# A two-block transformer kernel: the feed-forward computed in rows, activations stationary, 128 tokens rounded and 32 in plain fp32

## The chip, the cores and the metric

The kernel runs on the eight cores of one Trainium2 chip, in one launch. Each core computes 32 of the 256 tokens of the output; what its tokens depend on in the first block it computes itself. The metric is the device time of the slowest core, in microseconds (us).

## The reference

Two transformer blocks on 256 tokens of width 2048, all in fp32. The change touches the feed-forward of the first block, which has 5632 hidden units:

```python
u = rms_norm(h, norm2_g[l])
gate, up = jnp.split(u @ w_gate_up[l], 2, axis=-1)
h = h + (jax.nn.silu(gate) * up) @ w_down[l]
```

Around it stand, before: an RMS norm, one projection, dilated attention beside an RWKV-7 time mixing, and the output projection; after: the final norm, and a second block (a projection, a convolution group and windowed attention, an output projection, and an expert layer, `peer`, that picks 128 rows each of two tables per token and so gathers 64 transfers of 1 MB on each core).

## The kernel before

All activations lie transposed, features on the 128 partitions and tokens along the free side: `xT` is 16 tiles of 256 tokens. The second block needs only the last 160 tokens (`LATE`, `N1` = 160) of the first block's output projection and feed-forward: 128 tokens of attention window and the core's own 32 (`OWN`).

Every weight matrix is cut into units of 512 KB, 128 partitions of 1024 floats (`SLOT`), that are 8 tiles of 128x128: one output tile by 8 tiles of the inner dimension. The stages (line 68) are qkv, z, out, gu, down, in2, out2 and wq; "gu" has 176 units (44 hidden tiles, for each two units of gate and two of up), "down" has 96 (16 output tiles of 6 units, of which the sixth is half a unit, `unit_width`).

**The path of a unit.** SP fetches unit g (`fetch`, line 639) into one of 8 raw slots (`RAW2`), as soon as the unit that lay there is split. ACT makes the rounded high part in fp32r (`convert`, line 1359) into one of 6 slots (`W2`), which must have been used by PE (`w_used`). The low part, raw minus high, is made in turn by POOL (`split`, line 680, even units) and DVE (line 1736, odd units). PE waits for it (`wait_split`) and multiplies. A product in near-fp32 is high by high, high by low and low by high; the activations are split in the same way (`uh`, `ul`; for the hidden values `gh`, `gl`).

**PE in gu and down.** `pair_unit` (line 800) holds the weights stationary, 128x128 at a time, and moves the activations: 320 columns (high and low of 160 tokens) over the high weights (line 809), then 160 columns over the low weights (line 811), 8 times per unit. The results are tiles of features by tokens, in two halves of a PSUM bank. Per hidden tile n (line 2032) DVE adds the halves of the gate sums (`add_halves`, line 1729), scales them by the root of the token norm, ACT applies Silu, DVE adds and scales the up sums, multiplies, and ACT and DVE make the high and low parts of the product. In down, DVE adds each tile to `xT` (lines 2077 and 2079), and ACT and DVE go on with the squares and gains of the next norms, tile by tile, one tile behind PE (lines 1601 to 1613).

**Before gu** PE waits for `u_ready`, which line 1720 (`low_x`) raises tile by tile for the low parts of the normed activations.

**After down** the matmuls are plain fp32 on raw weights, with the activations stationary: `rows_unit` (line 1156) puts 64 or 32 tokens on as many columns of the array and moves 512 weights, two or four such products in column groups side by side (line 1164); `turn_rows` (line 1177, matmul at line 1182) turns the rows back into tiles of features. SP fetches these units into the 8 raw slots and into the freed slots of high and low parts, 20 units in all. Line 864 (qkv, the values) is the one rounded product before the change that has the activations stationary and moves 512 weights. `sub_scores` (line 1296, matmul at line 1303) computes 8 small plain products of 32 tokens by 128 keys in four column groups.

## Time and profile before

| | before |
|---|---|
| runs, us | 1563.73, 1572.05, 1629.1 (median 1572.05) |
| profiled execution, us | 1563.62 |
| its span (slowest core, core 1), us | 1561.7 |
| spans of the eight cores, us | 1544.2 to 1561.7 |
| granted TensorE clock, mean of a core | 0.955 to 0.965 |
| PE busy (matmuls) | 1379.7 us, 88% |
| DVE, ACT, POOL busy | 892.5, 682.8, 708.3 us |
| DMA moved | 348.38 MB, mean 223 GB/s |

PE is TensorE's matmul queue, PEld its weight loads, DVE is VectorE, ACT is ScalarE, POOL is GpSimd, SP issues the weight transfers. L809 is line 809 of the kernel. Matmuls are pipelined: one takes about 0.17 us longer from start to end than its columns, so what one costs in a row of many is the distance from start to start. A plain fp32 matmul appears as two records. Busy times are of the slowest core.

### The profile page before, as it was taken

What the parts mean: (1) busy time and instruction counts of PE and PEld (TensorE: products, weight loads), DVE (VectorE), ACT (ScalarE), POOL (GpSimd) and SP (SyncE); (2) the same over time, 40 slices, a digit from 0 to 9 for tenths busy, and PEclk for the clock granted to TensorE, in tenths of its full rate; (3) what the DMA queues carried; (4) which work ended last, traced back from release to release, by engine and by line L of the source; (5) the groups of instructions that cost most, each with busy time, mean ns of one, the idle gap of its engine ahead of it and who ended that gap; (6) DMA issues with size and microseconds to landing.
All of it is one profiled execution on the core that took longest, in us unless ns stands there. A gap on an engine that the chain in (4) does not pass through costs nothing.

```text
span 1561.7 us, 25912 instructions; the slowest of 8 cores (1544.2 to 1561.7 us)
## 1 busy us (share of the span) xinstructions
PE 1379.7 (88%) x10712; PEld 1123.3 (72%) x10712; DVE 892.5 (57%) x1369; ACT 682.8 (44%) x1100; POOL 708.3 (45%) x397
## 2 busy tenths in 40 slices
PE   5999999988788798999999999999997787387778
PEld 4887887877777788999999999999982322122222
DVE  5541677767445787766666666677663431533334
ACT  5434665655533355555555555555541221210000
POOL 2457654421566454655555555667750000232230
PEclk9999999989999989999999999999999896689999
DMA  7667544432000467777777777767789999499997
GB/s 236 207 197 194 182 143 123 142 113 82 16 17 16 142 193 243 268 251 257 249 257 255 248 261 242 253 224 248 264 265 331 329 336 343 161 337 341 332 340 288
DMA packets 91590, 348.38 MB, mean 223 GB/s; under 512 B 10272, under 2 KB 14512, under 8 KB 83152
## 3 DMA queue, kind: packets, MB, share of 16 engines
q1 hardware_dynamic: 76368, 272.24, 52.6%
q0 software_dynamic: 11936, 72.11, 14.1%
q10 hardware_dynamic: 3168, 2.36, 0.6%
q8 instruction: 85, 1.39, 0.4%
q14 instruction: 33, 0.27, 0.1%
HBM read 345.62 MB, written 1.05 MB: 222 GB/s over the span
## 4 chain that ended last, share of the span: by engine, by line
PE 59%; DMA 20%; DVE 13%; ACT 2%; POOL 2%; issue 2%; SPq 0%; ACTq 0%; DVEq 0%; POOLq 0%
PE ps L809 29%; PE ps L811 12%; DMA arena<-v,raw 10%; PE ps L796 4%; PE ps L1060 3%; DMA under_w<-w_in 3%; DVE wl L1739 2%; PE ps L864 2%; POOL wl L684 2%; DMA under_w<-w_wq 2%; PE ps L1336 2%; DMA arena<-w_in 1%; DMA arena<-w_wq 1%; DMA xT<-x 1%; DMA raw<-w_out 1%
## 5 line engine op out<-in xcount | busy, mean ns | idle before, releaser
L809 PE MATMUL ps<-uhl,wh 128*128 128x320 f32 (+2 forms) x1488 | 414.7, 360 | 31.3 <-DVE uhl L1720 22.7
L684 POOL TENSOR_TENSOR wl<-raw,wh 128x1024 fp32r<-128x1024 f32 x123 | 303.4, 2473 | 301.7 <-ACT wh L1366 300.6
L811 PE MATMUL ps<-uhl,wl 128*128 128x160 f32 (+2 forms) x1488 | 362.8, 244 | 0.0
L809 PEld LDWEIGHTS ps<-uhl,wh 128*128 128x128 f32 x1488 | 285.7, 192 | 40.5 <-issue 21.1
L1366 ACT ACTIVATE wh<-raw 128x1024 fp32r<-128x1024 f32 x226 | 230.2, 1040 | 186.9 <-PE ps L811 96.1
L811 PEld LDWEIGHTS ps<-uhl,wl 128*128 128x128 f32 x1488 | 290.3, 195 | 0.3 <-issue 0.2
L1739 DVE TENSOR_TENSOR wl<-raw,wh 128x1024 fp32r<-128x1024 f32 (+1 forms) x103 | 179.0, 1742 | 33.4 <-ACT wh L1366 33.4
L684 POOL TENSOR_TENSOR wl<-arena,wh 128x1024 fp32r<-128x1024 f32 x45 | 113.1, 2518 | 78.3 <-ACT wh L1366 78.3
L2288 DVE SCALAR_TENSOR_TENSOR arena<-arena,ps 128x2048 f32<-128x2048 f32 x32 | 73.2, 2288 | 127.2 <-DMA arena<-v,raw 127.2
L809 PE MATMUL ps<-uhl,more_w 128*128 128x320 f32 x464 | 123.1, 349 | 0.0
L809 PE MATMUL ps<-ghl,wh 128*128 128x320 f32 x448 | 119.7, 353 | 2.4 <-DVE wl L1739 2.4
L1336 PE MATMUL ps<-arena,xT 128*32 128x512 f32 x256 | 121.4, 619 | 0.3 <-ACT xT L1684 0.3
L1729 DVE TENSOR_REDUCE ps<-ps 128x160 f32<-128x320 f32 (+1 forms) x98 | 48.9, 499 | 119.0 <-PE ps L811 118.5
L1366 ACT ACTIVATE wh<-arena 128x1024 fp32r<-128x1024 f32 x90 | 89.9, 1017 | 51.0 <-PE ps L811 51.0
L811 PE MATMUL ps<-uhl,more_w 128*128 128x160 f32 x464 | 108.8, 234 | 0.0
L811 PE MATMUL ps<-ghl,wl 128*128 128x160 f32 x448 | 106.7, 238 | 0.0
L796 PE MATMUL ps<-uhl,wh 128*128 128x256 f32 x544 | 105.8, 296 | 0.0
L1739 DVE TENSOR_TENSOR wl<-arena,wh 128x1024 fp32r<-128x1024 f32 (+1 forms) x45 | 89.5, 1992 | 8.7 <-ACT wh L1366 8.7
L796 PEld LDWEIGHTS ps<-uhl,wh 128*128 128x128 f32 x544 | 89.4, 201 | 4.5 <-issue 3.8
L1328 PE MATMUL ps<-uhl 128*128 128x512 f32 x128 | 40.0, 436 | 58.2 <-DVE arena L2288 54.4
L811 PEld LDWEIGHTS ps<-uhl,more_w 128*128 128x128 f32 x464 | 88.4, 190 | 0.0
L809 PEld LDWEIGHTS ps<-ghl,wh 128*128 128x128 f32 x448 | 85.6, 191 | 2.6 <-DVE wl L1739 2.6
(397 smaller groups left out, 2581.9 us busy)
## 6 DMA issues: line engine op xcount, KB each, us to landing
raw<-w_gu SPq DMA_DIRECT2D x88, 512.0 KB, 4.7
arena<-w_gu SPq DMA_DIRECT2D x88, 512.0 KB, 4.6
raw<-w_z SPq DMA_DIRECT2D x54, 512.0 KB, 4.5
raw<-w_qkv SPq DMA_DIRECT2D x48, 512.0 KB, 4.8
raw<-w_out SPq DMA_DIRECT2D x40, 512.0 KB, 4.5
raw<-w_down SPq DMA_DIRECT2D x40, 512.0 KB, 4.8
arena<-w_down SPq DMA_DIRECT2D x40, 512.0 KB, 4.9
under_w<-w_in SPq DMA_DIRECT2D x10, 1024.0 KB, 21.8
```

What stands on the lines that cost most here:

```text
L684: pool.tensor_tensor(w_lo(g)[:, 0:width], raw_of(g)[:, 0:width], w_hi(g)[:, 0:width].bitcast(F32), ALU.subtract).then_inc(lo_by["pool"], 1)
L796: ins = pe.matmul(out, w[:, at], x(c), start=first and c == n == 0, stop=last and c == UKT - 1 and n == 2)
L809: pe.matmul(bank(b)[:, at:at + 2 * n].rearrange("p (n t) -> p n t", n=2), w_hi(g)[:, tile_c], pair[:, :, k0 + c, cols], start=first and c ...
L811: ins = pe.matmul(bank(b)[:, at:at + n], w_lo(g)[:, tile_c], pair[:, 0, k0 + c, cols], start=False, stop=last and c == kt - 1, skip_group_ ...
L864: ins = pe.matmul(bank(4 + 2 * half + t).rearrange("p (n t) -> p n t", n=2), x[:, 4 * n + c, t * P:(t + 1) * P], w[:, g % RING:g % RING + ...
L1060: ins = pe.matmul(bank(at + 4 * g)[hp:hp + HD, k * CH:(k + 1) * CH], Bf[a][hp:hp + HD, k, :], rhs, start=True, stop=True)
L1328: ins = pe.matmul(bank(b), SEL[:, t, :], XN_T[:, b * 512:(b + 1) * 512], start=True, stop=True)
L1336: ins = pe.matmul(bank(4 + b)[0:OWN, :], COEF[:, t, :], VROWS[:, t % NROWS, b * 512:(b + 1) * 512], start=t == 0, stop=t == OWN - 1)
L1366: act.activation(w_hi(g)[:, 0:width], raw_of(g)[:, 0:width], ACT.Copy).then_inc(hi_ready, 1)
L1729: return dve.tensor_reduce(out, bank(b)[:, 0:2 * n].rearrange("p (n t) -> p t n", n=2), AX, ALU.add)
L1739: dve.tensor_tensor(w_lo(g)[:, 0:width], raw_of(g)[:, 0:width], w_hi(g)[:, 0:width].bitcast(F32), ALU.subtract).then_inc(lo_by["dve"], 1)
L2288: dve.scalar_tensor_tensor(out=row, in0=row, scalar=1.0, in1=ps[:, 0:4, :].rearrange("p b n -> p (b n)"), op0=ALU.mult, op1=ALU.mult, accu ...
```

## The change

The eight 128x128 tiles of a unit are no longer eight inner tiles of one output tile but four output tiles by two inner tiles. `row_source` fetches them out of four stored units, in four pieces of 1 KB a partition. `four_tiles` takes two such units. For each inner tile the activations of the first 128 of the 160 tokens are stationary, and 4 x 128 weights move: high by high, low by high, high by low. The last 32 tokens are computed in plain fp32 from the raw weights, for each inner tile four products of 32 stationary columns and 128 moving ones, in the four column groups; these follow each unit, and only then is the unit free (`w_used`), the raw slot too. So SP waits for `w_used` where it waited for the split, also for the first eight units of in2.

The results are rows: 128 tokens by 512 features, and 32 tokens by 4 x 128 features beside them. Gate and up of four hidden tiles make a pair of blocks (16 units, 11 pairs); Silu, scaling by token (now a factor per partition, `rstd_by_token`) and the product are made on rows, once per pair. Five transposes on PE (`turn_rows_back`) turn the product back, four units into the next pair, and ACT and DVE take high and low parts from there. Down has four blocks of 22 units; a block is copied out by ACT, turned, and added to `xT` four tiles at once. The norm work of the last four tiles follows after down; the sums over the squares are now asked for after the eighth unit of in2 instead of the fourth (`SQUARES_AFTER`). The half units are gone: 264 units in gu and down instead of 272, with the same bytes. The per-tile work of DVE and ACT in gu (line 2032 on, line 1591 on) is removed.

```diff
+PAIRS, PAIR_U, BLOCK_U = 11, 16, 22
...
+STAGES = [("qkv", 48), ("z", 54), ("out", 32), ("gu", 176), ("down", 88), ("in2", 52), ("out2", 32), ("wq", 32)]
...
+SQUARES_AFTER = UKT - 1
+DOWN_KEPT, DOWN_TURNED = 8, 4
...
+            def row_source(g, name, j):
+                if name == "w_gu":
+                    n, half, s = j // PAIR_U, j // UKT % 2, j % UKT
+                    first, apart, k = 4 * UKT // 2 * n + 2 * half + 2 * s // UKT, 4, 2 * s % UKT
+                else:
+                    b, s = j // BLOCK_U, j % BLOCK_U
+                    first, apart, k = 4 * DOWN_U * b + 2 * s // UKT, DOWN_U, 2 * s % UKT
+                return A[name][first:first + 3 * apart + 1:apart, :, k * P:(k + 2) * P].rearrange("i p c -> p i c")
...
-                    if before == G0 - 1 and g >= G0 + RING:
+                    if g >= G0 + RING:
...
+                source = row_source(g, name, j) if G0 <= g < B2 else A[name][j]
+                place = tiled(raw_of(g)) if G0 <= g < B2 else raw_of(g)
+                sp.dma_start(place, source).then_inc(arrival_sem(g), 16)
...
+            def four_tiles(a, r, g, hi, lo, plain, first, last, each=None):
+                for n in range(2):
+                    wait_split(pe, g + n)
                     for k in range(2):
-                        if n == j == 0 and k:
-                            pe.wait_ge(u_ready, 2 * DT)
-                        pair_unit(2 * (n % 2) + j, G0 + 4 * n + 2 * j + k, UHL, UKT * k, first=k == 0, last=k == 1,
-                                  cols=LATE).then_inc(w_used, 1)
-                    if n == j == 0:
+                        if each:
+                            pe.wait_ge(u_ready, each + 2 * n + k + 1)
+                        cols = slice(k * P, (k + 1) * P)
+                        for m, (x, w) in enumerate(((hi, w_hi), (lo, w_hi), (hi, w_lo))):
+                            pe.matmul(tiled(bank(a), P), x(2 * n + k), tiled(w(g + n))[:, :, cols],
+                                      start=first and n == k == m == 0, stop=last and n == k == 1 and m == 2)
+                    if each == DT and n == 0:
                         pe.wait_ge(res_ready, DT)
+                    if each:
+                        pe.wait_ge(last_u, (each - DT) // 4 + 1)
+                    for k in range(2):
+                        for q in range(4):
+                            at = q * 2 * P + k * P
+                            ins = pe.matmul(bank(r)[q * OWN:(q + 1) * OWN, 0:P], plain(2 * n + k),
+                                            raw_of(g + n)[:, at:at + P], start=first and n == k == 0,
+                                            stop=last and n == k == 1)
+                    ins.then_inc(w_used, 1)
...
+            def turn_rows_back(done):
+                for c in range(4):
+                    pe.transpose(bank(4)[:, c * P:(c + 1) * P], EARLY_ROWS[:, c * P:(c + 1) * P], ident)
+                pe.transpose(bank(5)[:, 0:P], LAST_ROWS, ident).then_inc(done, 1)
+            def turn_product(n):
+                pe.wait_ge(product_made, 2 * n + 2)
+                if n:
+                    pe.wait_ge(gu_ev, n)
+                    pe.wait_ge(gh_ready, 2 * n)
+                turn_rows_back(gu_turned)
...
+            early = slice(W0, W0 + P)
+            for n in range(PAIRS):
+                if n:
+                    pe.wait_ge(gu_kept, 2 * n)
+                for half in range(2):
+                    if n and half:
+                        pe.wait_ge(product_made, 2 * n)
+                    for s in range(4):
+                        k0 = 4 * s
+                        four_tiles(2 * half, 2 * half + 1, G0 + PAIR_U * n + UKT * half + 2 * s,
+                                   lambda k: uh[:, k0 + k, early], lambda k: ul[:, k0 + k, early],
+                                   lambda k: U_LAST[:, k0 + k, :], s == 0, s == 3,
+                                   each=DT + k0 if n == half == 0 else None)
+                        if n and s == 1 and half == 0:
+                            turn_product(n - 1)
...
-            for d in range(DT):
-                if d < 2:
-                    pe.wait_ge(up_sum, FT - 1)
...
+            def turn_down(b):
+                pe.wait_ge(rows_kept, 2 * b + 2)
+                if b == 0:
+                    pe.wait_ge(gu_ev, PAIRS)
+                    pe.wait_ge(gh_ready, 2 * PAIRS)
                 else:
-                    pe.wait_ge(res_ready, DT + d - 1)
-                for q in range(DOWN_U):
-                    if d == 0:
-                        pe.wait_ge(gu_ev, min(UKT * (q + 1), FT))
-                    pair_unit(d % 2, D0 + DOWN_U * d + q, GHL, UKT * q, min(UKT, FT - UKT * q), q == 0,
-                              q == DOWN_U - 1, cols=slice(0, N1)).then_inc(w_used, 1)
+                    pe.wait_ge(res_ready, DT + 4 * b)
+                turn_rows_back(rows_turned)
+            pe.wait_ge(gu_kept, 2 * PAIRS)
+            pe.wait_ge(product_made, 2 * PAIRS)
+            for b in range(4):
+                if b >= 2:
+                    pe.wait_ge(rows_kept, 2 * b - 2)
+                for s in range(PAIRS):
+                    if b == 0:
+                        pe.wait_ge(gu_ev, s + 1)
+                        pe.wait_ge(gh_ready, 2 * s + 2)
+                    k0 = 4 * s
+                    four_tiles(b % 2, 2 + b % 2, D0 + BLOCK_U * b + 2 * s, lambda k: gh[:, k0 + k, :],
+                               lambda k: gl[:, k0 + k, :], lambda k: G_LAST[:, k0 + k, :], s == 0, s == PAIRS - 1)
+                    if s == 1 and b == 0:
+                        turn_product(PAIRS - 1)
+                    elif s == 1:
+                        turn_down(b - 1)
...
+                    if b == 0 and k == 1:
+                        turn_down(3)
...
+            def high_parts(n):
+                act.wait_ge(gu_turned, n + 1)
+                act.activation(gh[:, 4 * n:4 * n + 4, :], bank(4).rearrange("p (c t) -> p c t", c=4), ACT.Copy)\
+                    .then_inc(gh_ready, 1)
+                act.activation(G_LAST[:, 4 * n:4 * n + 4, :], bank(5)[:, 0:P].rearrange("p (c t) -> p c t", c=4),
+                               ACT.Copy).then_inc(gh_ready, 1)
+            for n in range(PAIRS):
+                for u in range(PAIR_U):
+                    g = G0 + PAIR_U * n + u
+                    convert(g + W2)
+                    if n == 0 and u == 5:
+                        root(2, rstd[:, 0:N1], nrm[:, 0:N1])
+                    if n and u == 3:
+                        high_parts(n - 1)
+                    if u == 7:
+                        act.wait_ge(w_used, g + 1)
+                        if n:
+                            act.wait_ge(product_made, 2 * n)
+                        else:
+                            act.wait_ge(token_rstd, 1)
+                        act.activation(GS, bank(0), ACT.Silu, scale=TOKEN_RSTD[:, 0:1]).then_inc(gu_kept, 1)
+                        act.activation(GS_LAST, bank(1)[:, 0:P], ACT.Silu, scale=TOKEN_RSTD[:, 1:2]).then_inc(gu_kept, 1)
...
+            for b in range(4):
+                for u in range(BLOCK_U):
+                    g = D0 + BLOCK_U * b + u
+                    if g + W2 < B2:
+                        convert(g + W2)
+                    if b == 0 and u == 3:
+                        high_parts(PAIRS - 1)
+                    if b and u in (5, 7, 9, 11):
+                        norm_down(4 * (b - 1) + (u - 5) // 2)
+                act.wait_ge(w_used, g + 1)
+                if b == 0:
+                    act.wait_ge(gu_turned, PAIRS)
+                else:
+                    act.wait_ge(rows_turned, b)
+                act.activation(EARLY_ROWS, bank(b % 2), ACT.Copy).then_inc(rows_kept, 1)
+                act.activation(LAST_ROWS, bank(2 + b % 2)[:, 0:P], ACT.Copy).then_inc(rows_kept, 1)
+            for d in range(DT - 4, DT):
+                norm_down(d)
...
+                if c % 4 == 3:
+                    tiles, gain = slice(c - 3, c + 1), PAR["n2"][0]
+                    dve.wait_ge(res_ready, c + 1)
+                    dve.tensor_tensor(U_LAST[:, tiles, :], xT[:, tiles, T - OWN:T],
+                                      par[:, gain + c - 3:gain + c + 1].unsqueeze(2).to_broadcast([P, 4, OWN]),
+                                      ALU.mult).then_inc(last_u, 1)
...
+            def make_product(n):
+                dve.wait_ge(w_used, G0 + PAIR_U * (n + 1))
+                dve.wait_ge(gu_kept, 2 * n + 2)
+                if n:
+                    dve.wait_ge(gu_turned, n)
+                dve.scalar_tensor_tensor(out=EARLY_ROWS, in0=bank(2), scalar=TOKEN_RSTD[:, 0:1], in1=GS,
+                                         op0=ALU.mult, op1=ALU.mult).then_inc(product_made, 1)
+                dve.scalar_tensor_tensor(out=LAST_ROWS, in0=bank(3)[:, 0:P], scalar=TOKEN_RSTD[:, 1:2], in1=GS_LAST,
+                                         op0=ALU.mult, op1=ALU.mult).then_inc(product_made, 1)
+            def low_parts(n):
+                dve.wait_ge(gh_ready, 2 * n + 1)
+                tiles = slice(4 * n, 4 * n + 4)
+                dve.tensor_tensor(gl[:, tiles, :], bank(4).rearrange("p (c t) -> p c t", c=4),
+                                  gh[:, tiles, :].bitcast(F32), ALU.subtract).then_inc(gu_ev, 1)
...
+            def add_down(b):
+                dve.wait_ge(rows_turned, b + 1)
+                x = xT[:, 4 * b:4 * b + 4, LATE]
+                by_tile = lambda m, width: m[:, 0:4 * width].rearrange("p (c t) -> p c t", c=4)
+                dve.tensor_tensor(x[:, :, 0:P], x[:, :, 0:P], by_tile(bank(4), P), ALU.add)
+                dve.tensor_tensor(x[:, :, P:N1], x[:, :, P:N1], by_tile(bank(5), OWN), ALU.add)\
+                    .then_inc(res_ready, 4)
```

## Rows read from the trace of the kernel before

**Rows 1.** The page's chain that ended last, by line, share of the span

```profile
PE ps L809 29%; PE ps L811 12%; DMA arena<-v,raw 10%; PE ps L796 4%; PE ps L1060 3%; DMA under_w<-w_in 3%; DVE wl L1739 2%; PE ps L864 2%; POOL wl L684 2%; DMA under_w<-w_wq 2%; PE ps L1336 2%; DMA arena<-w_in 1%; DMA arena<-w_wq 1%; DMA xT<-x 1%; DMA raw<-w_out 1%
```

**Rows 2.** Busy us (x instructions) by engine in four stretches, PEclk, DMA share, GB/s

```profile
610.00:615.00 5.00, 5.00 (x23) 5.00 (x24) 1.65 (x3) 1.30 (x2) 2.46 (x1) 0.57 1.02 365
...
610.00:1163.00 553.00, 550.62 (x4212) 550.31 (x4214) 366.36 (x473) 314.99 (x419) 342.49 (x134) 0.99 0.75 252
...
700.00:800.00 100.00, 100.00 (x771) 100.00 (x771) 64.34 (x97) 57.36 (x73) 57.77 (x24) 1.00 0.77 254
...
1163.00:1562.00 399.00, 297.21 (x1124) 104.65 (x1124) 151.12 (x243) 61.76 (x145) 67.92 (x69) 0.89 0.92 314
```

**Rows 3.** PE timeline, line 864: start us, length us, what, x records

```profile
153.22 0.62 PE L864 MATMUL ps<-wh,uhl 128*128 128x512 f32 x2
...
153.90 0.62 PE L864 MATMUL ps<-wh,uhl 128*128 128x512 f32 x2
```

**Rows 4.** Timeline of PE, line 1303 and what follows it, from two narrow windows

```profile
1327.63 0.52 PE L1303 MATMUL ps<-arena 128*32 128x128 f32 x12
...
1327.75 0.40 PE L1303 MATMUL ps<-arena 128*32 128x128 f32 x8
...
1327.97 0.61 PE L1164 MATMUL ps<-arena 128*32 128x512 f32 x4
```

**Rows 5.** Timeline of PE, in2: lines 1164 and 1182 in turn, from three windows

```profile
1278.58 1.04 PE L1164 MATMUL ps<-arena,under_u 128*32 128x512 f32 x8
...
1279.56 1.08 PE L1182 MATMUL ps<-arena 128*128 128x32 f32 x8
...
1279.70 0.50 PE L1182 MATMUL ps<-arena 128*128 128x32 f32 x3
...
1280.37 0.28 PE L1182 MATMUL ps<-arena 128*128 128x32 f32 x1
...
1280.57 1.07 PE L1164 MATMUL ps<-arena,under_u 128*32 128x512 f32 x8
```

**Rows 6.** Timeline at the start of gu, PE, ACT, DVE and POOL

```profile
609.88 0.63 PE L809 MATMUL ps<-uhl,wh 128*128 128x320 f32 x1 [4.57 <-DVE uhl L1720]
...
609.32 1.04 ACT L1366 ACTIVATE wh<-raw 128x1024 fp32r<-128x1024 f32 x1
...
610.39 1.23 DVE L1739 TENSOR_TENSOR wl<-raw,wh 128x1024 fp32r<-128x1024 f32 x1 [0.56 <-ACT wh L1366]
...
611.38 2.46 POOL L684 TENSOR_TENSOR more_w<-arena,more_w 128x1024 fp32r<-128x1024 f32 x1 [3.42 <-ACT more_w L1366]
```

**Rows 7.** Timeline of SP's issues at the end of down

```profile
1145.67 4.21 SPq L657 DMA_DIRECT2D raw<-w_in  x4
...
1151.80 6.93 SPq L657 DMA_DIRECT2D arena<-w_in  x4
```

**Rows 8.** DMA totals from 1400 to 1500 us

```profile
DMA packets 4637, 33.76 MB, mean 338 GB/s; under 512 B 518, under 2 KB 518, under 8 KB 518
```

**Rows 9.** Groups by line, 610 to 1163 us: busy us, mean ns, idle before

```profile
L1739 DVE TENSOR_TENSOR wl<-raw,wh 128x1024 fp32r<-128x1024 f32 (+1 forms) x45 | 90.5, 2019 | 9.1 <-ACT wh L1366 9.1
...
L1729 DVE TENSOR_REDUCE ps<-ps 128x160 f32<-128x320 f32 x88 | 43.9, 499 | 119.0 <-PE ps L811 118.5 <-ACT misc L1384 0.4
...
L684 POOL TENSOR_TENSOR wl<-arena,wh 128x1024 fp32r<-128x1024 f32 x45 | 113.1, 2518 | 78.3 <-ACT wh L1366 78.3
```

**Rows 10.** The page's DMA issues (us to landing); SP timeline at the start

```profile
raw<-w_gu SPq DMA_DIRECT2D x88, 512.0 KB, 4.7
...
2.15 3.36 SPq L671 DMA_DIRECT2D xT<-x  x2
```

**Rows 11.** DMA queues from 10 to 16 us: packets, MB, share of 16 engines

```profile
q10 hardware_dynamic: 386, 0.39, 21.1%
```

**Rows 12.** DMA queues from 0 to 20 us

```profile
q10 hardware_dynamic: 1056, 1.05, 22.2%
```

**Rows 13.** DMA queues from 200 to 330 us, POOL's queue

```profile
q0 software_dynamic: 1536, 1.58, 6.4%
```

164 lines of the change are left out of this document (78 added, 86 removed).

## The prediction, made before the changed kernel was run

> **What bounds the kernel now.** I began with the chain that ended last [rows 1]: its two largest entries, 29% and 12% of the span, are lines 809 and 811, the two matmuls of `pair_unit` on TensorE (PE). Then came the busy time by stage [rows 2]. Between 610 and 1163 us, the feed-forward (the stages "gu" and "down"), PE is busy 550.62 of 553 us at a granted clock of 0.99, which is the 2.4 GHz level. VectorE (DVE) has 366 us of work there, ScalarE (ACT) 315, GpSimd (POOL) 342, and the DMA engines are at 0.75. So only PE's own pace counts: 771 matmuls in 100 us, 16 to a weight unit, are 48.2 units, 2.07 us each. The stage holds 264 units' worth (176, and 96 of which 16 are half units), 264 x 2.07 = 547 us. The rest of 553 is a start at the low clock (0.57 in the mean from 610 to 615). After 1163 us the picture turns: the DMA share is 0.92, and the chain of the tail is made of weight transfers.
>
> **The unit after the change.** Per unit `four_tiles` issues 6 rounded (fp32r) matmuls of 512 columns and 8 plain fp32 ones of 128 columns on 32 stationary columns, in four column groups. In columns that is 3072 of rounded work where 3840 stood. No row shows the mixture, but each part has a near row.
> *Rounded.* Line 864 already computes with activations stationary and 512 columns moving. Its triples start 0.68 us apart (153.22 and 153.90) [rows 3], so one costs 0.227 us. The last of the six counts only for its columns (512 / 2.4 GHz = 0.213 us): 5 x 0.227 + 0.213 = 1.35 us.
> *Plain.* A plain matmul is two records. Eight of 128x32 by 128 columns on four column groups are line 1303. Twelve of its records start from 1327.63 on, eight of them from 1327.75, and the next line follows at 1327.97 [rows 4]: bursts of four, 0.113 us apart. The unit's 16 records are four such bursts: 0.45 us. Alone, one after the other, 8 matmuls x 4 passes x 53 ns (128 / 2.4 GHz) would be 1.71 us; the same sharing shows at line 1164, whose eight records (four matmuls of 512 columns, each two records of 0.43 us) take 0.98 us from 1278.58 to the line after them [rows 5].
> *The two changes between 128 and 32 stationary columns.* From 1278.58 eight records of 1164 stream 0.85 us, and line 1182 with 128 columns starts at 1279.56: 0.13 us of gap. Back the other way, the last 1182 record starts at 1280.37, streams 0.03 us, and 1164 starts at 1280.57: 0.17 us [rows 5]. A first weight load that can't be done ahead adds about 0.03 us: 1182's first two records are 0.14 us apart, all eight 0.116 in the mean (0.81 / 7). I put it on each side. So a unit pays 0.13 + 0.17 + 0.06 = 0.36 us.
> Sum: 1.35 + 0.45 + 0.36 = 2.16 us against 2.07. The columns saved are spent again on plain work and on switching. Over 264 units: +24 us. Bounds: both gaps at 0.12 and no load shown give 2.04; bursts at the 0.14 us that the first two records of 1182 are apart, and gaps of 0.2, give 2.37. Between them I take the nearest rows, 2.16.
> A measured size in the Trainium skill would make the plain part dearer: "TensorE: Matmul & The Clock Gate", Part 3, has three column tiles running 2.38 times as fast as one after another. By that factor of 0.79 the plain part is 1.71 / 3.17 = 0.54 us, an estimate from that page, and the unit 2.25 us, which would be another 24 us; the trace's bursts are at the full factor of four, and I go by them.
>
> **The turns back.** Each of 11 pairs of gate and up blocks and 4 blocks of down needs five 128x128 transposes on PE. At 1182's 0.116 us a record [rows 5] that is 0.58 us, 14 times within the stage: +8 us. The fifteenth lies in "in2", which waits for DMA.
>
> **Seams.** *Start.* PE stands idle 4.57 us until 609.88 for the last low parts (line 1720) [rows 6], and then runs at the low clock. `four_tiles` waits tile by tile, so PE starts on the first tiles when "out" ends, at 605.3 (609.88 - 4.57). But the weight splits hold it next: unit 3 is converted at 609.32 to 610.3 and split until 611.6, unit 4 on POOL until 613.84 [rows 6]; at 2.16 us a unit PE wants them at 611.8 and 613.9. I take -5 us (bounds -8, with all of the low clock saved, and 0).
> *Gate to down.* PE must wait for the last product: one 128x512 operation on DVE and one of 128 columns, about 1 us. +1 us.
> *Tail.* Today the first 8 transfers of "in2" are issued from 1145.67 to 1158.7, as soon as a slot is split [rows 7]. In future a raw slot is read by PE's plain products too, so SP waits for `w_used`, and the eighth is issued when "down" ends. That lead lost is 2 to 3 units of 1.55 us (524 kB at 338 GB/s [rows 8]) in a tail that DMA bounds: +4 us (bounds 0 and 8). The norm work of the last four tiles (four ACT operations a tile, of a third of a microsecond and more, some 6 us in all) now comes after "down", but with 20 slots being filled behind it it costs nothing; without that cover it would cost those 6.
>
> **What stays hidden.** DVE loses 88 reductions of 0.50 us [rows 9] and, for each of 44 tiles, four small operations; it gains 22 products and 11 low parts. All of that is off the path: per pair (34.6 us) DVE has 8 splits of 2.0 us and some 2 us more, POOL 8 of 2.5, ACT 16 conversions of 1.04 [rows 6] and four operations. The raw ring: SP issued the two x loads that have the new shape in 3.36 us, 1.7 us each, still under a unit's 2.16; a transfer lands in 4.7 us [rows 10], converts in 1.04, splits in 2.5. Together that is 9.9 us, and it is wanted 7 units = 15.1 us after its slot came free. The cover is 5 us.
>
> **Sum.** +24 + 8 + 1 - 5 + 4 = +32 us. The profiled execution took 1563.6 us (span 1561.7); so 1595.6. The lowest of the runs shown equals it, their median of 1572.05 is 8 us above; I take a median half that distance above the profiled execution, before (1568) and after: about 1600.
>
> **Rivals.** *B, the switches cost nothing* (the other side). If the plain loads slip in under the last rounded matmul and groups start as their columns fall free, a unit is 1.36 + 0.45 = 1.81 us, -69 us over 264, in all about 1507. It decides from 1.92 us a unit, where the sum comes to -2%. Against it speak both gaps in [rows 5]; for it only that those are fp32 to fp32. Chance 0.12, with halfway cases (1.9 us).
> *C, 1 KB pieces.* Each unit is now read as four pieces of 1 KB per partition, not one of 4 KB; PE's pace needs 243 GB/s. The x loads have that shape: the 386 packets of ACT's queue took 21.1% of 16 engines' 6 us from 10 to 16 us, 52 ns each [rows 11], 1.7 us a unit (32 packets per engine); over 0 to 20 us 1056 packets took 22.2%, 67 ns, 2.15 us a unit, just PE's pace [rows 12]; POOL's own (1536 in 6.4% of 130 us) 87 ns, 2.8 us a unit, +170 us, 1770 [rows 13]. The new transfers go through a hardware queue like the x loads. A bound just over PE's gives 1610 to 1660. Chance 0.07. The Trainium skill ("DMA: Bandwidth & Descriptors", Latency and other measured facts) has 164 GB/s where rows lie 2 MiB apart. The four pieces of a gate or up unit lie 2 MiB apart, partitions 4 KB; if the blocks' distance counts, a unit takes 3.2 us, an estimate from that page, and the kernel about 1870. No row here shows such a distance; its chance is 0.02.
> *D, the plain products don't share the array.* 1.71 us in place of 0.45: +333 us, 1930. Against it [rows 4]. Chance 0.03.
> *E, slots freed late.* If issue, landing and both passes took more than 15.1 us per 7 units, say transfers landing in 12 us, PE would wait some 0.1 us a unit: +26 us, about 1625. Chance 0.10.
>
> **How the numbers follow.** The forecast A has 0.66 and a range of its own from 2.07 to 2.27 us a unit, 1575 to 1628. Two per cent, about what a measurement of this kernel tells from no change, is 31 us on 1568, that is 1599: A falls on either side of it almost evenly, leaning over it slightly, because waits that I don't see only add. Faster 0.12 (B); same 0.34; slower 0.54 (half of A, C with its second rule, D, E, and the lean). The range leaves out B, D and the dear half of C, some 0.2 in all: 1550 to 1660.
>
> **What the profile after would show.** PE busy throughout at clock 1.00, and a unit's stretch of 2.16 us: triples of 0.68, plain bursts 0.11 apart, a gap of 0.17 before and 0.13 after them. B: no gaps. C: PE waiting for ACT conversions that wait for DMA, DMA share near 1. E: the same waits at a DMA share of 0.75. Wrong would be above all the price of a switch: 0.1 us on each is 53 us over 528 switches.

## The result, and the profile after

The changed kernel takes 1615.55 us (median of 4 runs, 1606.53 at the lowest) against 1569.93 before: a ratio of 1.0285 [1.0204, 1.0366], slower. The profiled execution took 1611.36 us against 1563.62, its slowest core (core 0) a span of 1609.5 against 1561.7. The forecast was 1600 for the median and 1595.6 for the profiled execution. One execution on either side fell into a slow state of one die (1687.22 and 1629.1): the medians have it in, and the ratio goes by the others alone, whose medians are 1611.36 and 1567.82.

The page of the changed kernel: the clock and the DMA share in 40 slices, then lines of the queues, the chain that ended last, the costliest groups, and the DMA issues with their median landing time at the end of the line.

```profile
PEclk9999998989999999999999999999998887589999
DMA  8767643331101578899899998688889999499997
...
DMA packets 191823, 348.56 MB, mean 217 GB/s; under 512 B 10144, under 2 KB 149552, under 8 KB 183376
...
PE ps L1148 23%; DMA arena<-v,raw 10%; PE ps L1157 8%; PE ps L809 4%; PE ps L822 4%; PE ps L1073 3%; DMA under_w<-w_in 3%; DMA arena<-w_gu 3%; DVE wl L1848 2%; PE ps L877 2%; PE ps L824 2%; DMA raw<-w_out 1%; DMA arena<-w_wq 1%; PE ps L1414 1%; DMA arena<-w_in 1%
...
L1443 ACT ACTIVATE wh<-raw 128x1024 fp32r<-128x1024 f32 x222 | 231.9, 1057 | 230.4 <-DMA raw<-w_gu 70.4
...
raw<-w_gu SPq DMA_DIRECT2D x88, 512.0 KB, 7.1
arena<-w_gu SPq DMA_DIRECT2D x88, 512.0 KB, 8.0
...
raw<-w_down SPq DMA_DIRECT2D x44, 512.0 KB, 4.9
```

The chain's first entries were lines 809 and 811, with 41% of the span [rows 1]; in their place stand 1148, the rounded matmuls of `four_tiles`, and 1157, its plain ones. New in it are the transfers `arena<-w_gu`, with 3%. The last lines fit that: a gate-up unit landed in 4.7 us [rows 10] and now takes 7 to 8, while a unit of `w_down`, read in 1 KB pieces too (3 MiB apart, not 2), takes 4.9. ScalarE waits 70 us for `raw<-w_gu` in the sum; 55 of them remain on the slowest core of e2 below, where a unit is one stretch again. Such waits are no loss of time by themselves; they become one where the cover is used up.

The timeline of TensorE on core 0 of the changed kernel, two units of gate-up (start us, length us):

```profile
851.22 0.73 PE L1148 MATMUL ps<-wh,uhl 128*128 128x512 f32 x2
851.79 0.39 PE L1148 MATMUL ps<-wl,uhl 128*128 128x512 f32 x1
852.02 0.62 PE L1148 MATMUL ps<-wh,uhl 128*128 128x512 f32 x2
852.48 0.39 PE L1148 MATMUL ps<-wl,uhl 128*128 128x512 f32 x1
852.80 0.64 PE L1157 MATMUL ps<-arena 128*32 128x128 f32 x16
853.37 0.74 PE L1148 MATMUL ps<-wh,uhl 128*128 128x512 f32 x2
...
855.54 0.73 PE L1148 MATMUL ps<-wh,uhl 128*128 128x512 f32 x2
```

From 851.22 to 853.37 is one unit, from 851.22 to 855.54 two: 2.16 us each, of which 1.58 lie between the first rounded matmul and the first plain one, and 0.57 between that and the next rounded one. With 1.35 us of rounded and 0.45 us of plain work, as forecast, the change to 32 columns takes 0.23 us and the change back 0.12.

Stretches of core 0 by engine, in the columns of [rows 2]: steady gate-up, the troubled part of gate-up's start, the seam between gate-up and down, steady down, and the tail.

```profile
700.00:900.00 200.00, 198.95 (x2025) 131.53 (x2024) 94.05 (x60) 103.19 (x113) 117.03 (x46) 1.00 0.92 240
...
640.00:660.00 20.00, 16.94 (x141) 11.48 (x142) 8.24 (x8) 9.12 (x10) 10.36 (x5) 0.83 0.74 208
990.00:1010.00 20.00, 15.59 (x139) 10.26 (x135) 9.22 (x6) 7.82 (x8) 10.15 (x4) 0.86 0.60 189
1100.00:1150.00 50.00, 50.00 (x509) 33.09 (x507) 19.06 (x21) 29.41 (x41) 28.29 (x12) 1.00 0.81 242
1201.00:1609.00 408.00, 305.59 (x1129) 106.96 (x1125) 153.41 (x249) 65.98 (x159) 67.92 (x69) 0.87 0.92 310
```

In gate-up and in down the same 240 GB/s flow, but they keep the DMA engines busy to 0.92 in the one and 0.81 in the other; before it was 0.77 at 254 [rows 2].

**Where the time came from, by core.** The stage counts here from the end of "out" (its last matmul on `mixed`) to the first matmul of "in2"; behind it I count the rows of `rows_unit`, which are "in2" and the two stages after it, from the first matmul to the last. Before it is 552.9 to 560.2 us on the eight cores, median 555.3; after it is 588.7 to 600.8, median 591.1: +35.8 us where +28 was forecast (24 + 8 + 1 - 5). The rows behind it take 176.6 us before and 180.2 after in the median over the cores: +3.6 where +4 was forecast. The slowest cores add up as follows: "out" ends 2.8 us earlier (599.9 against 602.7), the stage is 40.6 longer (600.8 against 560.2), the rows behind it 6.3 (180.1 against 173.8) and what follows 3.7; together the 47.8 us between the spans.

**The seam between gate-up and down.** TensorE on core 3, the last plain group of gate-up and the first units of down:

```profile
979.90 0.64 PE L1157 MATMUL ps<-arena 128*32 128x128 f32 x16
985.01 1.19 PE L1148 MATMUL ps<-wh,ghl 128*128 128x512 f32 x2 [4.46 <-issue]
...
987.84 1.08 PE L1157 MATMUL ps<-raw,arena 128*32 128x128 f32 x16
...
991.48 0.64 PE L1157 MATMUL ps<-raw,arena 128*32 128x128 f32 x16
```

TensorE stands idle for 4.46 us and then runs at the low clock: the first pair of rounded records takes 1.19 us where 0.73 is usual. Two units take from 985.01 to 992.05 (991.48 and a plain group of 0.57), 7.04 us where 4.32 is usual: 2.7 more. Over the eight cores the idle time is 3.9 to 5.3 us. The kernel before has none here: on its core 1 the last matmul of gate-up begins at 975.96 and the first of down at 976.03. VectorE on core 0 at the same seam:

```profile
1002.59 1.75 DVE L1848 TENSOR_TENSOR wl<-arena,wh 128x1024 fp32r<-128x1024 f32 x1 [1.56 <-ACT wh L1443]
1004.26 0.74 DVE L2166 SCALAR_TENSOR_TENSOR arena<-ps,arena,misc 128x512 f32<-128x512 f32 x1
1004.92 0.34 DVE L2168 SCALAR_TENSOR_TENSOR arena<-ps,arena,misc 128x128 f32<-128x128 f32 x1
```

The product (lines 2166 and 2168) takes the 1 us that was forecast. But it is queued behind a weight split (line 1848) that itself waits 1.56 us for ScalarE's conversion, while TensorE has been without work since 1000.87 (its last plain group began at 1000.30).

**The start of gate-up.** On core 3 TensorE goes from "out" into gate-up with 0.4 us between them. On core 0 3 us lie between them (599.9 to 602.9), of which it waits 2.6 for the last sums of "out" into `xT` (line 2129), as cores 1 (3.3) and 6 (1.7) do too; that has nothing to do with the transfers. Later core 0 runs short of weights. Two of its waits in gate-up, one for a weight split and one for the first pair's product, which stands in VectorE's queue among such splits:

```profile
631.84 0.72 PE L1148 MATMUL ps<-wh,uhl 128*128 128x512 f32 x2 [1.75 <-POOL wl L698]
653.78 1.12 PE L1166 MATMUL ps<-consts,arena 128*128 128x128 f32 x4 [3.06 <-DVE arena L2168]
```

The DMA view of core 0 from 610 to 640 us has the gate-up transfers of this stretch, median us to landing at the end:

```profile
q1 hardware_dynamic: 6844, 6.80, 90.3%
...
arena<-w_gu SPq DMA_DIRECT2D x7, 512.0 KB, 12.2
raw<-w_gu SPq DMA_DIRECT2D x6, 512.0 KB, 10.1
```

In the kernel before the same view of its core 1 has 4.7 and 5.0 us, and 274 GB/s; here it is 228. So my cover of 5 us was used up. Core 0's stage is 12 us longer than core 3's (600.8 against 588.7), 9.6 of them in gate-up (402.5 against 392.9) and 2.6 ahead of it.

### The profile page after: what moved, and what is told of

It reads as the page before. It is cut to its first block, busy times and chain, and to the rows that moved or that the text cites. A ratio compares the mean times of both kernels' runs of the same rounds, so it can differ in the third digit from the quotient of the medians.

```text
span 1609.5 us, 28888 instructions; the slowest of 8 cores (1589.0 to 1609.5 us)
## 1 busy us (share of the span) xinstructions
PE 1422.6 (88%) x12371; PEld 961.5 (60%) x12371; DVE 797.4 (50%) x1118; ACT 679.9 (42%) x1056; POOL 697.3 (43%) x393
## 4 chain that ended last, share of the span: by engine, by line
PE 55%; DMA 23%; DVE 14%; issue 3%; ACT 3%; POOL 2%; SPq 0%; ACTq 0%; DVEq 0%; POOLq 0%
PE ps L1148 23%; DMA arena<-v,raw 10%; PE ps L1157 8%; PE ps L809 4%; PE ps L822 4%; PE ps L1073 3%; DMA under_w<-w_in 3%; DMA arena<-w_gu 3%; DVE wl L1848 2%; PE ps L877 2%; PE ps L824 2%; DMA raw<-w_out 1%; DMA arena<-w_wq 1%; PE ps L1414 1%; DMA arena<-w_in 1%
## 5 line engine op out<-in xcount | busy, mean ns | idle before, releaser
L1848 DVE TENSOR_TENSOR wl<-raw,wh 128x1024 fp32r<-128x1024 f32 x101 | 161.3, 1598 | 119.3 <-ACT wh L1443 119.3
L822 PE MATMUL ps<-uhl,wh 128*128 128x320 f32 (+2 forms) x544 | 163.4, 374 | 24.6 <-DVE uhl L1830 15.5
L1148 PE MATMUL ps<-wh,uhl 128*128 128x512 f32 x472 | 162.2, 425 | 4.3 <-DVE xT L2129 2.6
L824 PE MATMUL ps<-uhl,wl 128*128 128x160 f32 (+2 forms) x544 | 137.6, 253 | 0.0
L822 PEld LDWEIGHTS ps<-uhl,wh 128*128 128x128 f32 x544 | 106.4, 196 | 33.7 <-issue 19.6
L824 PEld LDWEIGHTS ps<-uhl,wl 128*128 128x128 f32 x544 | 107.9, 198 | 0.3 <-issue 0.2
L1148 PE MATMUL ps<-more_w,uhl 128*128 128x512 f32 x348 | 96.7, 413 | 0.0
L809 PEld LDWEIGHTS ps<-uhl,wh 128*128 128x128 f32 x544 | 91.8, 207 | 4.5 <-issue 3.1
L1148 PE MATMUL ps<-wl,uhl 128*128 128x512 f32 x236 | 94.0, 398 | 0.0
L1157 PE MATMUL ps<-raw,arena 128*32 128x128 f32 x2112 | 85.5, 280 | 0.8 <-DVE xT L2129 0.8
L1157 PE MATMUL ps<-arena 128*32 128x128 f32 x2112 | 85.9, 281 | 0.0
```

The lines of the kernel that those rows point to most:

```text
L809: ins = pe.matmul(out, w[:, at], x(c), start=first and c == n == 0, stop=last and c == UKT - 1 and n == 2)
L822: pe.matmul(bank(b)[:, at:at + 2 * n].rearrange("p (n t) -> p n t", n=2), w_hi(g)[:, tile_c], pair[:, :, k0 + c, cols], start=first and c ...
L824: ins = pe.matmul(bank(b)[:, at:at + n], w_lo(g)[:, tile_c], pair[:, 0, k0 + c, cols], start=False, stop=last and c == kt - 1, skip_group_ ...
L1148: pe.matmul(tiled(bank(a), P), x(2 * n + k), tiled(w(g + n))[:, :, cols], start=first and n == k == m == 0, stop=last and n == k == 1 and ...
L1157: ins = pe.matmul(bank(r)[q * OWN:(q + 1) * OWN, 0:P], plain(2 * n + k), raw_of(g + n)[:, at:at + P], start=first and n == k == 0, stop=la ...
L1848: dve.tensor_tensor(w_lo(g), raw_of(g), w_hi(g).bitcast(F32), ALU.subtract).then_inc(lo_by["dve"], 1)
```

## The experiments

My theory after this look: (1) a unit costs what was forecast, and so do its switches; (2) the gate-up transfers are slow because the four 1 KB pieces that a partition reads lie 2 MiB apart, which costs time on some cores; (3) the seam was sized wrongly because of the order on VectorE. Rivals: the plain products cost more or less than their share; it is the size of the pieces and not their distance; gate-up would be late whatever the transfers do. Seven kernels test these, one at a time or together, and an eighth is the version that all of it points to. The runs of the kernel before beside them have medians of 1573.72 us (e1, e2, e4, e7) and 1572.70 us (e3, e5, e6, e8).

### e1: the switches halved

```diff
-                    if each == DT and n == 0:
-                        pe.wait_ge(res_ready, DT)
...
+                for n in range(2):
                     for k in range(2):
                         for q in range(4):
```

> The changed kernel with the plain products after each two units instead of after each one, so half the switches between 128 and 32 stationary columns; the work is the same. Theory (a switch there and back costs a unit 0.36 us): 132 fewer of them, 47 us less than the changed kernel's 1611 us, about 1564, a mean of 1.98 us a unit. If the transfers of gate and up units then bind (they ran at 0.92 of the DMA engines' time with units 2.16 us apart, so 2.0 us a unit at best), a part of it is lost again, about 1572. Rival (slots freed later cost what the switches gave): within 10 us of 1611, with PE waiting for splits.

Measured: 1610.43 us, ratio to the kernel before 1.0237 [1.0198, 1.0276]. The stage "down" is 179.2 to 184.3 us long on the eight cores, where it was 194.1 to 195.4: 15 us less for 44 switches there and back, 0.34 us each. Two units of down, on the slowest core:

```profile
1050.26 3.01 PE L1148 MATMUL ps<-more_w,ghl 128*128 128x512 f32 x12
1053.20 1.08 PE L1158 MATMUL ps<-arena 128*32 128x128 f32 x32
1054.21 0.73 PE L1148 MATMUL ps<-wh,ghl 128*128 128x512 f32 x2
```

From 1050.26 to 1054.21 are 3.95 us, where two units of the changed kernel take 4.32: 0.37 us for one switch there and back. Gate-up, from its first matmul to down's first, didn't gain but lost some 10 us: 402.8 to 415.7 us where it was 392.9 to 402.5. Its rows (slowest core, 700 to 900 and a part of down) and TensorE's longest sum of waits in gate-up (608 to 1010 us: sum, times, longest):

```profile
700.00:900.00 200.00, 184.41 (x1961) 137.68 (x1961) 89.02 (x60) 99.49 (x109) 106.32 (x43) 0.97 0.87 227
1100.00:1130.00 30.00, 30.00 (x328) 22.67 (x321) 15.85 (x10) 16.93 (x21) 17.43 (x8) 1.00 0.90 262
...
PE ps L1167 <- DVE arena L2169: 26.9, 10, 5.5
```

In down TensorE is busy throughout with 262 GB/s flowing; in gate-up it stands 16 us of 200 while only 227 GB/s come. The page has its gate-up units landing in 8.5 and 9.0 us. The price of a switch is right. The ten waits of the last line are one before each turn back: TensorE waits for the product of a pair, 16.6 to 26.9 us in all on the eight cores, where waits for weight splits make 5 to 15. It is the queue on VectorE again, as at the seam. This run alone can't tell whether slow transfers or slots that come free two at a time delay it; e8, which frees them in twos as well but has even transfers, doesn't show the waits.

### e2: whole units of 4 KB a partition

The host lays the weights out in the kernel's own order, and SyncE reads each unit as it lies.

```diff
-                source = row_source(g, name, j) if G0 <= g < B2 else A[name][j]
-                place = tiled(raw_of(g)) if G0 <= g < B2 else raw_of(g)
+                source, place = A[name][j], raw_of(g)
...
-    out["w_gu"] = units(gu)
+    out["w_gu"] = np.ascontiguousarray(row_units(units(gu), True).transpose(0, 2, 1, 3).reshape(-1, P, SLOT))
```

> The changed kernel with the weights of gate, up and down laid out on the host in the order in which the kernel takes them, so each unit is again one stretch of 4 KB a partition; nothing else. Theory (the four pieces 2 MiB apart make the transfers of gate and up slow, and the slow start of gu comes from that): landing back to 4.7 us, DMA share about 0.72 in gu, unit still 2.16 us where PE was already bound, 5 to 15 us less than 1611. Rival (the transfers are hidden behind PE): within 4 us of 1611.

Measured: 1607.52 us, ratio 1.0232 [1.0199, 1.0265]. Landing and share, from its page and its slowest core:

```profile
raw<-w_gu SPq DMA_DIRECT2D x88, 512.0 KB, 4.8
arena<-w_gu SPq DMA_DIRECT2D x88, 512.0 KB, 4.7
```

```profile
700.00:900.00 200.00, 200.00 (x2033) 132.48 (x2033) 73.66 (x64) 104.61 (x113) 109.16 (x46) 1.00 0.76 240
```

The same 240 GB/s at a share of 0.76, not 0.92; over the eight cores it is 0.76 to 0.83, in the changed kernel 0.90 to 0.92. The stage takes 586.0 to 591.4 us, median 587.9: 3.2 less than after, and no core stands out (core 0 had 600.8). So the pieces cost some 3 us on a usual core and up to 12 on the worst. The median of the runs is 8 us below the changed kernel's, but the intervals of the two ratios overlap, so that this alone is no proof. What follows the stage is longer here, from the first matmul of "in2" to the end some 414 us (median over the cores) where it is 408.5 after; why, I didn't find out. The layout alone is not the reason: e7, which reads the far pieces, has 414 as well.

### e3: 1 KB pieces, near each other

The unit is contiguous as in e2, but read in four pieces 128 KB apart: the piece size of the change without its distance. The partitions' pieces also lie 1 KB apart now, where they lay 4 KB apart.

```diff
+                source, place = A[name][j], raw_of(g)
+                if G0 <= g < B2:
+                    source = source.rearrange("(i q) (r c) -> (q r) i c", i=4, c=2 * P)
+                    place = tiled(place)
```

> The changed kernel with its weights laid out on the host so that a unit is one stretch of 512 KB again, but still fetched as four pieces of 1 KB a partition, now 128 KB apart instead of 2 MiB (3 MiB in down). If the distance is what slows the transfers: DMA share below 0.83 in gu, landing about 5 us, no waits of PE at the start of gu. If it is the size of the pieces: share 0.91 and landing 6 to 8 us, as in the changed kernel.

Measured: 1602.78 us (one run). Its page, and its slowest core from 700 to 900:

```profile
raw<-w_gu SPq DMA_DIRECT2D x88, 512.0 KB, 4.9
arena<-w_gu SPq DMA_DIRECT2D x88, 512.0 KB, 4.9
```

```profile
700.00:900.00 200.00, 200.00 (x2033) 132.47 (x2032) 76.53 (x64) 104.45 (x113) 109.03 (x46) 1.00 0.82 240
```

Landing is 4.9 us and the share 0.82 (0.80 to 0.84 on the eight cores). Of the rise in landing (4.7 to 7 or 8 us) the size of the pieces makes 0.2 us, where they lie the rest; of the rise in share (0.76 to 0.92) size makes some 0.05 and the place some 0.10. The stage takes 586 to 592 us, as in e2. It is not distance as such that is slow: in the changed kernel `w_down` is read in the same 1 KB pieces, 3 MiB apart and with partitions 4 KB apart, and lands in 4.9 us at a share of 0.81 (on the slowest core of e4 in 5.9 to 6.1, where gate-up's units take 10.8 to 11.9). So among the distances that stand in these kernels 2 MiB is the slow one; what makes it so no run here shows.

### e4: the last product ahead of one split

VectorE makes the product of a pair before the split that is due at that point. Of the diff, the part at the seam:

```diff
                     if b == u == 0:
                         finish_pair(PAIRS - 1, 0)
+                        split(D0 + W2 - 1)
```

> The changed kernel with one low part (the split of the fifth unit ahead) put behind the product of each pair on VectorE instead of ahead of it; nothing else. Theory (at the seam from gate to down the product stands behind a split whose conversion waits for a transfer, PE idles 4.5 us and comes back at the low clock): the gap falls to about 1.5 us and the clock stays up, 4 to 6 us less than 1611. Rival (the wait only moves to the late split): no change beyond 2 us.

Measured: 1611.84 us, ratio 1.0214 [1.0172, 1.0256], which doesn't tell it from the changed kernel. The seam itself, on core 0:

```profile
989.11 0.65 PE L1157 MATMUL ps<-arena 128*32 128x128 f32 x16
990.98 0.70 PE L1148 MATMUL ps<-wh,ghl 128*128 128x512 f32 x2 [1.23 <-issue]
```

TensorE stands idle for 1.23 us, where it was 4.41 on that core, and keeps its clock: the first pair takes 0.70 us, not 1.19. On six of the eight cores the idle time is 1.2 to 1.8 us; on core 2 it is 3.4 and on core 7 6.0, with the low clock after it. Down is shorter by what the low clock had cost (192.6 us against 195.3 on core 0). Core 0's stage is 585.9 us, below every core's of the changed kernel. The other cores' stages show no gain (591.6 to 612.3 us), and four are far worse: gate-up, up to down's first matmul, takes 404.4 to 417.9 us on cores 3, 4, 5 and 7. Core 3 and the page's landing times:

```profile
700.00:900.00 200.00, 183.24 (x1827) 120.63 (x1817) 78.69 (x55) 90.75 (x100) 102.40 (x41) 0.98 0.89 214
```

```profile
raw<-w_gu SPq DMA_DIRECT2D x88, 512.0 KB, 11.9
arena<-w_gu SPq DMA_DIRECT2D x88, 512.0 KB, 10.8
```

A share of 0.89 for 214 GB/s is the mark of the far pieces, at its worst here. Whether the new order had a part in that is open: the order alone on whole units was not run.

### e7: all plain products in one column group

Except in each sum's first and last unit, the plain products of all four quarters go to the first group of 32 columns. It leaves out the right sums of the last 32 tokens of the feed-forward.

```diff
-                            ins = pe.matmul(bank(r)[q * OWN:(q + 1) * OWN, 0:P], plain(2 * n + k),
+                            row = q if (first and n == 0) or (last and n == 1) else 0
+                            ins = pe.matmul(bank(r)[row * OWN:(row + 1) * OWN, 0:P], plain(2 * n + k),
```

> The changed kernel with the plain products of all but the first and last unit of each sum put into one column group instead of four; it leaves out the right sums of the last 32 tokens. Theory (four column groups work side by side, 16 records in 0.45 us): 8 matmuls one after another take 1.7 us, 1.26 us more in 212 units, 267 us more than 1611, about 1880. Rival (column groups bring nothing here): within 10 us of 1611.

Measured: 1880.16 us (one run). The timeline of its TensorE:

```profile
801.77 1.94 PE L1158 MATMUL ps<-arena 128*32 128x128 f32 x16
803.63 0.73 PE L1148 MATMUL ps<-wh,uhl 128*128 128x512 f32 x2
...
805.21 0.65 PE L1158 MATMUL ps<-arena 128*32 128x128 f32 x16
805.78 0.50 PE L1148 MATMUL ps<-more_w,uhl 128*128 128x512 f32 x1
```

The same 16 records take 1.86 us in one group (801.77 to 803.63) and 0.57 in four (805.21 to 805.78): 1.29 us, against the 1.26 between the forecast's 1.71 and 0.45. Rival D is ruled out, and the four groups do run at their full factor of four. The run shows one thing more about the transfers. With slower units it draws only 166 GB/s in gate-up and still has, on its page:

```profile
raw<-w_gu SPq DMA_DIRECT2D x88, 512.0 KB, 6.3
...
raw<-w_down SPq DMA_DIRECT2D x44, 512.0 KB, 3.9
```

So the pieces 2 MiB apart land late at a light load too.

### e8: e1 and e2 together

> The plain products after each two units, and the weights laid out on the host in the kernel's order. The first of these alone gained 0.18 us a unit in down and nothing in gu, where transfers landed in 9 us; the second alone brought the landing back to 4.7 us and the time to 1607. Theory (gu was held by the pieces 2 MiB apart): now both gain, 264 units of 1.98 us, 47 us less than 1607 and a few for the surer start, 1555 to 1562, faster than the kernel before (about 1570). Rival (slots freed two at a time hold gu, whatever the transfers): gu again about 395 us long, about 1592.

Measured: 1562.30 us, ratio 0.9935 [0.9918, 0.9953]: now below the kernel before. The slowest core from 700 to 900, and its seam:

```profile
700.00:900.00 200.00, 200.00 (x2192) 150.36 (x2191) 107.74 (x70) 113.32 (x124) 119.20 (x50) 1.00 0.86 259
```

```profile
966.93 1.19 PE L1147 MATMUL ps<-wh,ghl 128*128 128x512 f32 x2 [7.14 <-issue]
```

The stage takes 543.0 to 549.2 us on the eight cores, 586.0 to 591.4 in e2: 41.6 us less in the median. TensorE's idle time at the seam is some 2 us longer than in e2 (5.3 to 7.3 against 3.7 to 4.2 us), so that the 132 switches there and back gave some 44 us, 0.33 us each. TensorE is busy 200 of 200 us on all eight cores from 700 to 900, with no wait for the product: freeing slots in twos costs nothing there once the units land in time. In the runs it is 45 us against e2. Alone, the medians fell by 5 us with e1 (1615.55 to 1610.43) and by 8 with e2, neither clear of the noise; together they fall by 53. They are two bounds of one stage: TensorE can use the saved switches only if units land in time, and even transfers bring little while TensorE is the slower. With two units in a group the seam costs more (7.14 us idle and the low clock after it).

### e6: half of the plain products left out

e8, but the plain products of the first of each two units are left out (the last 32 tokens then lack half of their feed-forward sums).

```diff
-                    for k in range(2):
+                    for k in range(2) if n else ():
```

> As the run with the plain products after each two units and the weights in the kernel's order, but the first unit of each two has no plain products; it leaves out half of the sums of the last 32 tokens. The number of switches is the same, one burst less in each two units. Theory (16 plain records cost 0.45 us): 132 bursts, 59 us less than the run with them. Rival (a burst is hidden beside the rounded work, only the switches cost): within 15 us of that run.

Measured: 1530.61 us (one run), 32 us below e8 where 59 were expected. On core 2, which has few waits, the unit came down as the theory has it:

```profile
700.00:900.00 200.00, 198.83 (x1572) 143.66 (x1564) 142.75 (x75) 126.48 (x138) 146.40 (x56) 1.00 0.89 287
```

A unit now has 14 records in the mean (six rounded, eight plain), so 1572 are some 112 units in 200 us, 1.78 us each. In e8 a unit has 22, 2192 are about 100, 2.00 each. The 0.22 us saved are half of 0.45. The total misses because other bounds come up: 287 GB/s at a share of 0.89, idle time of 5.9 to 8.9 us at the seam, waits for the product again (10 of them, 10 us, on core 5), and on the slowest core TensorE is busy 192.7 of 200 us. Plain products at 0.45 us a unit are confirmed where TensorE bounds; that leaving them out gives the whole of it is not.

### e5: two units, whole units, product first

> As the run with the plain products after each two units and the weights in the kernel's order, with the product of each pair ahead of one split on VectorE as well. Theory: the gap at the seam from gate to down is 2 to 3 us shorter, and the clock stays up there: 3 to 5 us less than that run. Rival: the same as that run within 2 us.

Measured: 1560.08 us, ratio 0.9926 [0.9896, 0.9956]. Its seam on the slowest core:

```profile
967.60 1.19 PE L1147 MATMUL ps<-wh,ghl 128*128 128x512 f32 x2 [2.87 <-issue]
```

The idle time fell from 7.14 to 2.87 us, though this core's clock still drops; on cores 2, 5 and 6 it fell to 1.3 to 1.9 us, and they keep their clock (first pair 0.70 us). The stage takes 538.0 to 546.0 us on the eight cores, in the median 5.6 less than e8's. The median is 2 us lower, with intervals that overlap widely: that it beats the kernel before is shown, that it beats e8 is not.

## Why the prediction was right where it was, and wrong where it wasn't

**What bounds the kernel**: right for TensorE. It stays busy (200 of 200 us on core 3 from 700 to 900), and the stage's time follows its units. Not right for the slowest core's start of gate-up.

**The stage before**: two readings were off. "Out" ended at 603.0 and not at 605.3; what ran in between was gate-up's first unit. And the rest of the 553 us was not only the start at the low clock: five of the eight cores kept their clock there and their stages are still 552.9 to 555.5 us long. On every core one wait of 2.4 us for a weight split, a quarter into down, is part of that rest; it is gone in the changed kernel.

**The unit**: forecast 2.16 us, measured 2.16. Its terms: rounded 1.35 and plain 0.45 by the rows of lines 864 and 1303; e7 shows the factor of four and e6 the half burst (0.22). The Trainium skill's factor of 2.38 for three column tiles ("TensorE: Matmul & The Clock Gate", Part 3), by which I had the unit at 2.25 us, is not what this mixture of four groups shows: here it is 2.16. The switches: forecast 0.36 us there and back, measured 0.34 to 0.37 in down (e1) and 0.33 over the stage (e8 against e2). These were taken from plain-to-plain rows of another stage, and held for rounded-to-plain in their sum; the parts less so (0.20 us into the plain work and 0.16 out of it were forecast, 0.23 and 0.12 measured), which is some luck. Rival B is ruled out. Rounded and plain work together take 1.80 us a unit where 2.07 stood, so that 264 such pairs of switches are what makes the change slower: e8 takes half of them away and gets some 42 us back, net of a longer seam.

**The turns back**: five transposes on core 3 hold the next unit up by some 0.5 us (plain group at 707.24, next rounded matmul at 708.33, less the group's 0.57), against 0.58 forecast.

**The step that failed: "Gate to down. +1 us."** I counted the product's two operations and not what is queued ahead of them on VectorE, a split that waits for its conversion, nor the clock that an idle TensorE loses. Measured: 4.4 us of idle time and 2.7 us at the low clock, 7 us in place of 1, all of it new, as the seam before had neither. e4 moves the product, and on six of eight cores the idle time falls to 1.2 to 1.8 us.

**The start: -5 us.** The 4.57 us of idle time and the low clock behind it were core 1's. On the other seven cores of the kernel before TensorE stood 1.3 to 3.6 us at that place. In the changed kernel it waits there 0.8 to 3.4 us for the sums into `xT` (line 2129), and in e2, whose transfers are in time, 0.8 to 3.3 us. So the usual core gained half a us or so and not 5: the step took one core's wait for every core's. For the usual core my terms, put right, come to 24 + 8 + 7 - 0.5 - 2.4 = +36 us, an estimate from these rows, where +35.8 was measured. Both misses, the seam by 6 us and the start by 4 to 5, made the forecast too low.

**The other step that failed: "a transfer lands in 4.7 us ... The cover is 5 us."** That landing time belonged to transfers of 4 KB pieces. Those of the change land in 7 to 8 us in the median and in 10 to 12 on core 0 at the start of gate-up, where the cover is gone. Here rival E's condition ("transfers landing in 12 us") came true for a part of the stage and rival C's high DMA share (0.92) in all of gate-up. E's price was too low by its own terms: landing in 12 us makes 17.2 us where 15.1 are to be had, 0.3 us a unit and not 0.1; e4's core 3, with units landing in 11 to 12 us, lost 0.14 us a unit in gate-up (417.9 us against 393, the median of e2). What binds is not the pieces' size, as C had it, but where they lie, 2 MiB apart: e3 and e2 tell the two apart, and `w_down`, at 3 MiB, is not slow. The rule that I had given a chance of 0.02, that the Trainium skill's 164 GB/s at a pitch of 2 MiB ("DMA: Bandwidth & Descriptors", Latency and other measured facts) holds for pieces too, points the right way with too large a size: here it is 240 GB/s in the steady state at a share of 0.92, and 208 to 228 in bad stretches, not 164. My 1870 us for it was also summed wrongly, over all 264 units; only the 176 of gate-up have pieces 2 MiB apart, and 176 x 1.04 us would have made some 1780.

**The tail**: forecast +4 us for the lost lead, measured +3.6 in the median over the cores. That it is the lead was not tested, and the number proves little: from "in2"'s first matmul to the end the cores of e1 to e8, which lose the lead too, take 402.9 to 417.7 us, with 408.5 in the median in the changed kernel and 405 before. And the slowest core of before had a short tail (398.8 us; only core 0, with 397.4, had a shorter one), so the kernel's time rose by 10 there and not by 4. A sum for the slowest core from one execution has this uncertainty.

The miss of 15.8 us on the profiled execution (1611.4 against 1595.6) is thus made of 12.6 in core 0's stage (some 6 the seam, the rest the start and late transfers) and 6 in its tail, less 2.8 before the stage.

**Open**: why what follows the stage takes 6 us longer in e2 and e7, what it is about 2 MiB, and why four cores of e4 fare so much worse than any of the changed kernel. Plain products after each four units, which would take away some 64 more pairs of switches and hold slots longer, and the product first on whole units alone, were not tried.

## What to carry to other kernels

Where two kinds of matmul with different column tiling alternate, count the switches first: here the pair costs 0.33 to 0.36 us, as much as three quarters of the plain work that it lets in, and grouping them in twos is worth 42 us, nearly all that the change cost, but only with transfers that keep up. When a change cuts a transfer into pieces, take its landing time as unknown even if the bytes and the count stay the same, and lay the pieces side by side in memory if the host can. Take a wait from every core before you book it as a gain: the slowest core's may be its own. Where TensorE waits for one small operation, price what stands ahead of it in its engine's queue, and the clock afterwards, not the operation.

## What the runs showed of the hardware that I had not expected

- A 512 KB transfer in 1 KB pieces 2 MiB apart lands in 7.1 to 8.0 us at a share of 0.92 for 240 GB/s; 128 KB apart it lands in 4.9 us at 0.82, and 3 MiB apart (`w_down`) in 4.9 to 5.0 us at 0.81; whole 4 KB rows land in 4.7 to 4.8 us at 0.76. With TensorE slowed to 166 GB/s the far pieces still take 6.1 to 6.3 us (e7). With 4 KB rows the kernel drew 259 GB/s at 0.86 (e8) and 287 at 0.89 (e6).
- The far pieces make the cores uneven: in one execution of e4, gate-up up to down's first matmul took from 392.8 to 417.9 us. With whole units it was 391.4 to 395.7 (e2).
- 4.4 us without a matmul cost another 2.7 us, since TensorE went on at its low clock (pairs of records in 1.19 us, not 0.73); after 1.23 us of idle time the pair took 0.70 (e4), after 2.87 us 1.19 (e5). The idle time alone doesn't settle the first pair: on core 5 of the changed kernel it took 0.70 after 3.87 us.
- Two remedies whose medians were 5 and 8 us lower singly, within the noise, gave 53 us together.
